# State-space units without arithmetic on GpSimd, the eighth x tile in a buffer of its own, and the gated norm's root on ScalarE

### What is the reference?

```python
xbc = silu(causal_depthwise_conv(xbc, conv_w, conv_b))
xs, bm, cm = split(xbc)                       # 16 heads of 64, 2 groups with state 128
dt = softplus(dt + dt_bias); a = -exp(a_log)
# ssd_chunked, chunks of 128 tokens
a_cs = cumsum(dt * a)                         # within the chunk
L = exp(where(causal, a_cs[l] - a_cs[s], -inf))
y_diag = einsum('lsg,lsge,sgep->lgep', cb, L, xs * dt)
states = einsum('lgk,lge,lgep->gepk', bm, exp(a_cs[-1] - a_cs), xs * dt)
state  = exp(a_cs[-1]) * state + states       # from chunk to chunk
y_off  = einsum('lgk,gepk,lge->lgep', cm, state_before, exp(a_cs))
y = y_diag + y_off + d_skip * xs
y = y * silu(z)
y = y * rsqrt(mean(y * y over the group's 512) + EPS) * ssd_norm_w
```

### What was edited?

Five things are done. (1) In the chunk loop the products for the next state (xcd and the decayed state) move from GpSimd to VectorE. (2) The skip term d_skip * xs is no longer made by GpSimd: TensorE adds it in PSUM with two diagonal matrices per 128 channels, the high and the low bf16 part of d_skip, which VectorE builds once. (3) The decay rows are no longer spread into a block form for one matmul of 512 columns per four heads: four matmuls of 128 columns, each with a selector of its own, read the rows directly. (4) The root of the gated norm is made by ScalarE with logarithm and exponential, not by VectorE with Newton steps. (5) The eighth tile of xp has a buffer of its own, taken from the weight slots, and is loaded with the others; the first tiles of xm are loaded after the eight norms, and the evictions of the first value head wait for later norms' squares. The short corrections of the convolutions stay on GpSimd.

```diff
-BEGIN = "w12w345w6w"
+BEGIN = "w12w345w6w7"
...
-    spread = alloc([8, 4, 128], BF16)
+    SEL = alloc([16, 128], BF16)
     kv2 = at(pos_s, [2, 8, 256], BF16)
-    SEL = alloc([4, 128], BF16)
+    dgh = alloc([8, 128], BF16)
+    dgl = alloc([8, 128], BF16)
...
-    freeq.pop()
-    xst.append(at(slotpos[5], [2048], F32))
-    xst.append(xst[0])
+    xst += [at(slotpos[freeq.pop()], [2048], F32) for _ in range(2)]
...
     def norm_p(c):
...
-        act(xb[c % 2], xs_, AF.Square, scale=2048.0 ** -0.5, accum=ss)
+        squares.append(act(xb[c % 2], xs_, AF.Square, scale=2048.0 ** -0.5, accum=ss))
...
-        if c == 0:
-            last.append(load_x(7, xp, xs_, "pool"))
-            feed(1)
-        if c == 6:
-            freeq.append(5)
+        if c > 5:
+            freeq.append(11 - c)
+            last.append(len(P.recs))
             feed(1)
...
-        if c == 4 or c == 5:
-            load_x(c - 4, xm, xs_, "sp", last)
...
-                v0_chunk(xnP, c, lambda src, c=c: act(vtok_p[0][:, c, :], src, AF.Copy, scale=kdcol(0, c)))
+                def behind(src, c=c):
+                    i = act(vtok_p[0][:, c, :], src, AF.Copy, scale=kdcol(0, c))
+                    P.recs[i]["deps"].add(squares[min(7, c + 1 + (c > 0))])
+
+                v0_chunk(xnP, c, behind)
...
     for c in range(8):
         norm_p(c)
+    for c in range(2):
+        load_x(c, xm, xbuf[c], "sp", last[:1])
...
                 p = bank("L")
-                mm(p, SEL[:, g * 2 + q, :], spread[:, c].rearrange("p j t -> p (j t)"), True, True)
+                for hh in range(4):
+                    h = g * 8 + q * 4 + hh
+                    mm(p[:, hh * 128:(hh + 1) * 128], SEL[:, h, :], asp[:, c * 128:(c + 1) * 128], True, True)
...
-            tt(v3(xD), v3(xt[:, 0:512]), dskc[:, g * 8:(g + 1) * 8].unsqueeze(2).to_broadcast([128, 8, 64]), ALU.mult, "pool")
             tt(v3(t1), v3(pYo), bh(EA, c, g), ALU.mult)
-            tt(t1, t1, xD, ALU.add, "pool")
             pYd = bank("B")
             for t in range(4):
+                cs = slice(t * 128, (t + 1) * 128)
+                mm(pYd[:, cs], xsT[par][:, t, tsl], dgh[:, g * 4 + t, :], True, False)
+                mm(pYd[:, cs], xsT[par][:, t, tsl], dgl[:, g * 4 + t, :], False, False)
                 for hh in (2 * t, 2 * t + 1):
-                    mm(pYd[:, hh * 64:(hh + 1) * 64], M[:, hh, :], xt[:, hh * 64:(hh + 1) * 64], True, True)
+                    mm(pYd[:, hh * 64:(hh + 1) * 64], M[:, hh, :], xt[:, hh * 64:(hh + 1) * 64], False, hh == 2 * t + 1)
             tt(t1, t1, pYd, ALU.add)
             if c < 7:
-                tt(v3(xcd), v3(xt[:, 0:512]), bh(DTDS, c, g), ALU.mult, "pool")
+                tt(v3(xcd), v3(xt[:, 0:512]), bh(DTDS, c, g), ALU.mult)
                 pS = bank("B")
                 mm(pS, xt[:, 512:640], xcd, True, True)
                 Sg = Sst[:, g, :]
-                tt(v3(Sg), v3(Sg), bh(CD, c, g), ALU.mult, "pool")
+                tt(v3(Sg), v3(Sg), bh(CD, c, g), ALU.mult)
                 tt(Sg, Sg, pS, ALU.add)
...
         def fin(c):
-            r = newton(yp["ss"], EPS, 2)
+            r = yp["ss"]
+            act(r, r, AF.Ln, bias=epsc, table="exp")
+            act(r, r, AF.Exp, scale=-0.5, table="exp")
...
-    dma("pool", spread[96:128].rearrange("p c j t -> p (c j t)"), cstb[96:128, B_ROW:B_SEL])
-    a3 = asp.rearrange("p (c t) -> p c t", c=8)
-    for j in range(4):
-        ts(spread[0:96, :, j, :], a3[0:96], hm[0:96, j:j + 1], None, ALU.mult)
+    dma("pool", SEL.rearrange("p h n -> p (h n)"), cstb[:, B_SEL:B_END])
+    for k in range(8):
+        ts(dgh[:, k, :], ident, dskc[:, k:k + 1], None, ALU.mult)
+        stt(dgl[:, k, :], ident, dskc[:, k:k + 1], dgh[:, k, :], ALU.mult, ALU.subtract)
```

More of the change, by code:

```diff
@@ L18 @@
 XW = 1024
-ARENA = 212736
+ARENA = 212480
 NSLOT = 6
@@ L35 @@
 C_NW, C_NMW, C_MIXW, C_CW, C_CB, C_DTB, C_ALOG, C_DSK = 0, 16, 32, 48, 96, 108, 124, 140
-C_KDP, C_KD, C_EPSR, C_FLAG, C_EPS, C_ID, C_SMALL = 156, 188, 192, 196, 197, 204, 332
-C_HM, C_DMASK, C_TRI, C_STRI, C_ONES, C_END = 200, 332, 844, 972, 1100, 1228
-B_ROW, B_SEL, B_END = 0, 4096, 4096 + 512
+C_KDP, C_KD, C_EPSR, C_FLAG, C_EPS, C_ID, C_SMALL = 148, 180, 184, 188, 189, 192, 320
+C_DMASK, C_TRI, C_STRI, C_ONES, C_END = 320, 832, 960, 1088, 1216
+B_ROW, B_SEL, B_END = 0, 1024, 1024 + 2048
 class V:
@@ L539, in act @@
             c += 190.0
-        P.op("act", lambda e: e.activation(out=R(out), in_=R(in_), func=func, **kw), ins, outs, c, lat=0.0, table=table)
+        return P.op("act", lambda e: e.activation(out=R(out), in_=R(in_), func=func, **kw), ins, outs, c, lat=0.0, table=table)
     def dcost(out, two, eng="dve"):
@@ L578, in build_program @@
     pos_s = off[0]
-    spread = alloc([8, 4, 128], BF16)
+    SEL = alloc([16, 128], BF16)
     kv2 = at(pos_s, [2, 8, 256], BF16)
-    SEL = alloc([4, 128], BF16)
+    dgh = alloc([8, 128], BF16)
+    dgl = alloc([8, 128], BF16)
     SM = alloc([8, 8, 16], F32)
-    xD = alloc([512], F32)
+    asp = alloc([1024], BF16)
+    Sst = alloc([2, 512], F32)
     raw = alloc([12, 2, 3], F32)
@@ L586, in build_program @@
     htmp = alloc([12, 3], F32)
-    Sst = alloc([2, 512], F32)
     Sstb = alloc([2, 512], BF16)
@@ L605, in build_program @@
     cw = cv(C_CW, 48).rearrange("p (j c) -> p j c", j=4)
-    cb, dtb, abc, dskc = cv(C_CB, 12), cv(C_DTB, 16), cv(C_ALOG, 16), cv(C_DSK, 16)
-    hm = cv(C_HM, 4)
+    cb, dtb, abc, dskc = cv(C_CB, 12), cv(C_DTB, 16), cv(C_ALOG, 16), cv(C_DSK, 8)
     kdp, kd, epsr, flag, epsc = cv(C_KDP, 32), cv(C_KD, 4), cv(C_EPSR, 4), cv(C_FLAG, 1), cv(C_EPS, 1)
@@ L734, in transpose16 @@
                wv[:, half * 8:half * 8 + 8].unsqueeze(2).to_broadcast([128, 8, 128]), ALU.mult)
-    last = []
+    last, squares = [], []
     def norm_p(c):
@@ L950, in build_program @@
     group0[4]()
+    dma("pool", asp[96:128, :], cstb[96:128, B_ROW:B_ROW + 1024])
     dtP()
@@ L984, in build_program @@
     mid = alloc([1024], BF16)
-    spot(pos_x + 8192)
-    asp = alloc([1024], BF16)
     spot(pos_t)
@@ L1285, in build_program @@
     weave((rest, 0.0, 0.95), (group0[5:6] + group0[7:] + ssdP(1), 0.0, 0.85), ([(lambda c=c: main_in(c)) for c in range(8)], 0.03, 0.85),
-          ([lambda: (dma("pool", SEL.rearrange("p h n -> p (h n)"), cstb[:, B_SEL:B_END]), dtM())], 0.9, 0.9), (prod(0), 0.9, 1.0))
-    dma("pool", spread[96:128].rearrange("p c j t -> p (c j t)"), cstb[96:128, B_ROW:B_SEL])
-    a3 = asp.rearrange("p (c t) -> p c t", c=8)
-    for j in range(4):
-        ts(spread[0:96, :, j, :], a3[0:96], hm[0:96, j:j + 1], None, ALU.mult)
+          ([dtM], 0.9, 0.9), (prod(0), 0.9, 1.0))
+    dma("pool", SEL.rearrange("p h n -> p (h n)"), cstb[:, B_SEL:B_END])
+    for k in range(8):
+        ts(dgh[:, k, :], ident, dskc[:, k:k + 1], None, ALU.mult)
+        stt(dgl[:, k, :], ident, dskc[:, k:k + 1], dgh[:, k, :], ALU.mult, ALU.subtract)
     for i in range(len(units) - 1):
@@ L1453, in _consts @@
     blk, tok = np.arange(16), np.arange(1024) % 128
-    cstb[96:112, B_ROW:B_SEL] = np.tile(np.where(tok[None, :] // 8 < blk[:, None], -30000.0, 0.0), (1, 4))
-    cstb[96:112, B_SEL:B_END] = np.tile(np.arange(128)[None, :] // 8 == blk[:, None], (1, 4))
+    cstb[96:112, B_ROW:B_ROW + 1024] = np.where(tok[None, :] // 8 < blk[:, None], -30000.0, 0.0)
+    cstb[96:112, B_SEL:B_SEL + 2048] = np.tile(np.arange(128)[None, :] // 8 == blk[:, None], (1, 16))
     for h in range(16):
         for r in range(3):
-            cstb[32 * r + h, B_SEL + h // 4 * 128:B_SEL + (h // 4 + 1) * 128] = 1.0
-            cst[32 * r + h, C_HM + h % 4] = 1.0
+            cstb[32 * r + h, B_SEL + h * 128:B_SEL + (h + 1) * 128] = 1.0
     return rope_p, rope_m, cst, cstb
@@ L1507 @@
             (C_MIXW, np.concatenate([rows(ret_norm_w), rows(ssd_norm_w)], 1)), (C_CW, cwp), (C_CB, rows(conv_b)),
-            (C_DTB, bc(dt_bias)), (C_ALOG, bc(a_log)), (C_DSK, bc(d_skip))]
+            (C_DTB, bc(dt_bias)), (C_ALOG, bc(a_log)), (C_DSK, np.repeat(f(d_skip), 64).reshape(8, 128).T)]
     in_maps = []
```

### What does the profiler show before the change?

The page is one execution under the profiler, slowest core; times in us unless marked ns, Lnnn a source line. Parts: engine busy times, 40 slices in busy tenths (PEclk is TensorE's granted clock), DMA queues, the critical chain, the costliest instruction groups (busy, mean ns, idle before and its releaser), DMA issues.

```text
span 1691.2 us, 25498 instructions; the slowest of 8 cores (1687.4 to 1691.2 us)
## 1 busy us (share of the span) xinstructions
PE 1644.6 (97%) x9562; PEld 889.5 (53%) x9562; DVE 710.0 (42%) x1328; ACT 398.3 (24%) x763; POOL 189.2 (11%) x357
## 2 busy tenths in 40 slices
PE   4999999999899999999999999999999999999997
PEld 3887775444467667445444444444444444444443
DVE  4587667777765555547212111221112112111235
ACT  4543224667532222012110001110011100011013
POOL 1121113555400000000000000000000000000000
PEclk9999999999999999999999999999999999999999
DMA  9876424424184154662743545443544443544423
GB/s 229 204 160 126 90 47 73 76 51 74 26 176 73 33 96 79 172 100 39 126 79 57 81 70 100 75 75 51 100 75 75 75 75 63 96 78 79 84 68 157
DMA packets 23002, 154.78 MB, mean 92 GB/s; under 512 B 2560, under 2 KB 2816, under 8 KB 5568
## 3 DMA queue, kind: packets, MB, share of 16 engines
q0 software_dynamic: 17552, 124.66, 41.9%
q1 hardware_dynamic: 5328, 28.48, 4.9%
HBM read 260.54 MB, written 8.39 MB: 159 GB/s over the span
## 4 chain that ended last, share of the span: by engine, by line
PE 93%; DVE 2%; issue 2%; ACT 1%; DMA 1%; POOL 0%; DVEq 0%; ACTq 0%; POOLq 0%
PE psum L519 91%; PE psum L522 2%; DVE arena L549 1%; DMA arena<-w_v 1%; ACT arena L540 1%; DVE arena L558 1%; POOL arena L549 0%; DVE arena L553 0%; ACT L540 0%; DVEq L378 0%; DVEq L397 0%; POOL arena L553 0%; DVE arena L562 0%; ACTq L397 0%; POOLq L397 0%
## 5 line engine op out<-in xcount | busy, mean ns | idle before, releaser
L519 PE MATMUL psum<-arena 128*128 128x512 bf16 (+3 forms) x8826 | 1613.5, 344 | 15.8 <-DVE arena L549 6.5
L519 PEld LDWEIGHTS psum<-arena 128*128 128x128 bf16 x8826 | 844.9, 98 | 760.6 <-issue 28.7
L549 DVE TENSOR_TENSOR arena<-arena 128x512 bf16<-128x512 f32 (+6 forms) x341 | 164.7, 489 | 383.6 <-ACT arena L540 373.7
L540 ACT ACTIVATE arena<-psum 128x512 f32<-128x512 f32 (+4 forms) x234 | 130.6, 567 | 792.4 <-PE psum L519 771.0
L549 DVE TENSOR_TENSOR arena<-arena,psum 128x512 f32<-128x512 f32 x190 | 129.9, 686 | 375.2 <-PE psum L519 366.9
L540 ACT ACTIVATE arena<-arena 128x512 bf16<-128x512 f32 (+3 forms) x207 | 151.7, 744 | 377.6 <-DVE arena L549 200.2
L549 DVE TENSOR_TENSOR arena<-psum,arena 128x512 f32<-128x512 f32 (+5 forms) x251 | 176.4, 728 | 116.0 <-PE psum L519 93.6
L558 DVE SCALAR_TENSOR_TENSOR arena<-psum,arena 128x511 f32<-128x511 f32 (+2 forms) x164 | 111.5, 693 | 41.0 <-ACT arena L540 34.8
L540 ACT ACTIVATE arena<-psum,arena 128x128 f32<-128x128 f32 (+3 forms) x212 | 90.4, 540 | 101.2 <-PE psum L519 68.1
L549 POOL TENSOR_TENSOR arena<-arena 128x1 f32<-128x1 f32 (+4 forms) x128 | 88.8, 701 | 80.9 <-ACT arena L540 44.4
L558 DVE SCALAR_TENSOR_TENSOR arena<-arena 128x2 f32<-128x2 f32 (+3 forms) x191 | 70.6, 375 | 16.9 <-ACT arena L540 2.1
(11 more groups left out here) (20 smaller groups left out, 38.0 us busy)
## 6 DMA issues: line engine op xcount, KB each, us to landing
arena<-w_up POOLq DMA_DIRECT2D x32, 1024.0 KB, 10.9
arena<-w_down POOLq DMA_DIRECT2D x32, 1024.0 KB, 9.1
arena<-w_ret POOLq DMA_DIRECT2D x22, 1024.0 KB, 10.8
arena<-xm SPq DMA_DIRECT2D x16, 1024.0 KB, 10.3
arena<-w_xs POOLq DMA_DIRECT2D x8, 1024.0 KB, 13.1
arena<-w_out POOLq DMA_DIRECT2D x8, 1024.0 KB, 10.2
arena<-xp POOLq DMA_DIRECT2D x7, 1024.0 KB, 26.4
y<-arena SPq DMA_DIRECT2D x14, 512.0 KB, 2.7
```

The costliest lines, as they stand in the source:

```text
L519: P.op("pe", lambda e: e.matmul(R(out), lhsT=lhsT, rhs=rhs, start=start, stop=stop), [lhsT, rhs], [out], c, lat=163.0)
L540: P.op("act", lambda e: e.activation(out=R(out), in_=R(in_), func=func, **kw), ins, outs, c, lat=0.0, table=table)
L549: P.op(eng, lambda e: e.tensor_tensor(out=R(out), in0=R(a), in1=R(b), op=op), [a, b], [out], dcost(out, True, eng), lat=0.0)
```

### What were the times without the change?

| what | value |
|---|---|
| time, median of 3 runs | 1692.57 us (1691.65 to 1693.94) |
| profiled execution, its own time | 1692.72 us |
| span of its slowest core | 1691.2 us (all cores 1687.4 to 1691.2) |
| TensorE matmul busy | 1644.6 us, 97% |
| VectorE busy | 710.0 us, 42% |
| ScalarE busy | 398.3 us, 24% |
| GpSimd busy | 189.2 us, 11% |
| chain of waits, share of TensorE | 93% |
| mean DMA rate | 92 GB/s |

### Did it help?

Run time stayed within half a per cent, down by 0.39%.

The changed kernel takes 0.9961 of the time of the kernel before (95% interval 0.995 to 0.9973), about 6.6 us of 1692.57 us. The median of its seven executions is 1687.51 us; medians take in a few disturbed executions, which the ratios here leave out. In the profiled execution the slowest core has a span of 1687.1 us, the other seven 1679.5 to 1683.1 us; before, the eight cores had 1687.4 to 1691.2 us.

A forecast was written before the change was run, and what follows sets the result against it. TensorE was taken as the main limit in the state-space units, idle 13.2 of 230 us: 1692.6 - 10 (idle closed or filled) + 7.4 (new work) - 0.8 (start) = 1689.2 us, range 1681 to 1698.

The forecast's parts named there:

- About 10 of 13.2 us of idle TensorE time is closed or filled: State-space units, 270 to 500 us: of TensorE's 13.2 us idle, waiting for VectorE and ScalarE, about 10 go.
- The rival view: Follow-up rival for TensorE's waits, 240 to 520 us: new skip matmuls only fill them; no chance given.
- The prediction's remark that the skip could run where TensorE idles: State-space units: skip matmuls need no decay factors, so they can run where TensorE idles now.
- The skip costs 7.4 us with the decay steps: Work added on TensorE: 128 skip matmuls at 56 ns, 7.2 us, plus 0.2 us for decay steps.
- The decay steps' 0.2 us: TensorE: four matmuls of 128 columns replace one of 512 per decay step, 32 x 8 ns = 0.2 us.
- The state products on VectorE shorten the loop from state to state by about 1.2 us per chunk: Chunk loop: GpSimd's products of 1171 and 1404 ns take about 690 ns each on VectorE; about 1.2 us shorter.
- The other way: VectorE's queue keeps TensorE waiting, skip matmuls sit before ready work: 1692.6 + 7.4 = 1700 us; chance of slower 0.22.
- VectorE's load stays level: State-space units: VectorE takes on 28 x 0.69 = 19 us of products, loses about 18 us of Newton steps.
- the forecast of 18 us: VectorE's saving from dropping eight Newton roots of eight small operations, about 281 ns each: about 18 us.
- The eighth x tile saves 0.8 us at the start: First norms, 60 to 80 us: the late eighth x costs TensorE at most 0.8 us, which is saved.

### Why was the prediction right in the main?

Main cause: with the products for the state and the skip off GpSimd, TensorE's waits between 240 and 520 us fell from 13.1 to 1.7 us, and about 2.3 us of low TensorE clock behind such waits went with them; 6.7 us for the new skip matmuls were paid out of that. Undone one by one, the state products brought back 3.6 us of the waits, the skip 5.6 us and the root 1.2 us, together 10.4 of the 11.4 us. The sum is -11.4 - 2.3 + 6.7 = -7.0 us; the stretch from the state-space scalars to the output projection became 7.9 us shorter in the mean of the cores (441.5 to 433.6 us), and 0.9 us is not accounted for. The kernel was forecast 3.4 us faster (10 us of waits less, 7.4 us of work more, 0.8 us saved at the start), at 1681 to 1698 us, and is about 6.6 us faster, near 1686 us (0.9961, 0.995 to 0.9973). The direction and the mechanism held; mis-sized were the waits, by 1.4 us, the new work, by 0.7 us, and the start, for which no gain is shown, and the clock was left out. What no run separates is a faster engine from a better order: the program orders all engines' instructions anew after each edit.

- *About 10 of 13.2 us of idle TensorE time is closed or filled.* Closed, and more of it than forecast: 11.4 us of 13.1. The rival view, that the skip matmuls fill time in which TensorE would wait, is wrong: with these matmuls left out the waits were 2.0 us, and the kernel took 1676.65 us, 0.9911 of the kernel before. The prediction's remark that the skip could run where TensorE idles had no effect, since the idle time had gone for another reason and the skip cost 6.7 us in full.
- *The skip costs 7.4 us with the decay steps.* Leaving the skip out saved 6.7 us; the waits were 0.3 us longer then, so its matmuls take about 7.0 us of the 7.2 us forecast for them. The decay steps' 0.2 us were not measured. What the skip on TensorE does in return: with the skip back on GpSimd, 5.6 us of waits came back, and the time was the same (0.9953, 0.9936 to 0.997). As part of the change the move of the skip to TensorE is even at full clock (433.6 us either way for the stretch up to the output projection), not a gain; with the skip on GpSimd six cores lost clock there, 1.6 us in the mean of the eight.
- *The state products on VectorE shorten the loop from state to state by about 1.2 us per chunk.* Right in kind. Alone in the kernel before they brought 3.0 us (0.9982, 0.9972 to 0.9991) and took the waits from 13.1 to 9.8 us; put back on GpSimd in the changed kernel they cost 3.6 us of waits, 5.2 us of the stretch at full clock and about 2.9 us of time, though the intervals of the two times overlap (0.9966 to 0.999 and 0.995 to 0.9973). This is the part with the most effect on the stretch. The 1.2 us per chunk was not measured by itself; the 3.3 us of waits that the two products took away alone are about 0.24 us for each of the 14 steps from chunk to chunk.
- *The other way: VectorE, with the state products in its queue, keeps TensorE waiting as long as before, and the time is 1700 us.* It did not come. With the state products alone moved, VectorE was busy 181 and not 168 of 230 us, and TensorE's waits still fell, to 9.8 us.
- *VectorE's load stays level, since it loses about 18 us of Newton steps.* The load did stay level (168 to 166 us from 270 to 500 us, with 28 products of 685 ns added), and the loss was of the size forecast: the four groups of operations on two columns cost 23.9 us before and 4.1 us after. But only half of that is the root. With the root back on VectorE in the changed kernel these groups cost 14.1 us, 10.0 us more than without it. The other half went because the same small operations are shorter once GpSimd is nearly still, and larger ones became shorter, too. That the forecast of 18 us held is in part luck: the 281 ns that it took for each operation held this lengthening, unnoticed. Groups from 270 to 500 us (operands, count, busy us, mean ns, idle before), in the kernel before:

```profile
L558 DVE SCALAR_TENSOR_TENSOR arena<-arena 128x1024 bf16<-128x1024 f32 x16 | 23.4, 1460 | 0.5 <-issue 0.2
...
L540 ACT ACT_TABLE_LOAD x13 | 16.7, 1283 | 5.0 <-DVE arena L558 4.8
L558 DVE SCALAR_TENSOR_TENSOR arena<-psum,arena 128x511 f32<-128x511 f32 x22 | 16.4, 745 | 10.7 <-ACT arena L540 10.5
...
L549 DVE TENSOR_TENSOR arena<-arena 128x512 f32<-128x512 f32 x16 | 12.7, 791 | 14.1 <-ACT arena L540 13.8 <-DVE arena L549 0.2
...
L558 DVE SCALAR_TENSOR_TENSOR arena<-arena 128x2 f32<-128x2 f32 x40 | 10.3, 259 | 2.2 <-DVE arena L558 0.3 <-DVE arena L549 0.2
```

and in the changed kernel:

```profile
L540 ACT ACT_TABLE_LOAD x23 | 29.5, 1283 | 2.7 <-DVE arena L558 1.4 <-PE psum L519 1.0
...
L549 DVE TENSOR_TENSOR arena<-arena 128x512 f32<-128x512 f32 x30 | 20.1, 684 | 3.9 <-ACT arena L540 3.9
...
L558 DVE SCALAR_TENSOR_TENSOR arena<-arena 128x1024 bf16<-128x1024 f32 x16 | 19.5, 1219 | 0.2
...
L558 DVE SCALAR_TENSOR_TENSOR arena<-psum,arena 128x511 f32<-128x511 f32 x23 | 17.0, 744 | 3.1 <-ACT arena L540 3.1
...
L558 DVE SCALAR_TENSOR_TENSOR arena<-arena 128x2 f32<-128x2 f32 x12 | 1.9, 161 | 1.1
```

The large product with two operands in SBUF fell from 1460 to 1219 ns, the 128x512 one from 791 to 684, while the one that reads PSUM and SBUF stayed at 745 and 744 ns. The one on two columns fell from 259 to 161; with Newton's steps back on VectorE and GpSimd as still as in the changed kernel, 44 of them took 157 ns in the mean. The Trainium skill, SBUF — State Buffer, "Who interferes with whom", says that a VectorE instruction with two SBUF inputs contends with a GpSimd instruction that reads SBUF, and one with at most one SBUF input, outside VectorE's two-port modes, does not; these rows agree with it. The TENSOR_SCALAR on two columns has one SBUF operand and became shorter, too (434 ns before, 179 ns with Newton's steps in the changed kernel); why was not tried. Single operations of the kernel before show that overlap in time decides: the large product that began at 458.03 us, 0.05 us behind a GpSimd product, took 2.10 us; the one that began at 388.89 us, 0.23 us ahead of a GpSimd product, took 1.22 us, and that GpSimd product 2.12 us. By the rows, 16 x 241 ns + 16 x 107 ns + 40 x 102 ns = 9.6 us of VectorE's time before was of this kind in these three groups alone, and the prediction did not name it.

- *Not in the sum: TensorE's clock.* In the kernel before, the granted clock fell behind two of the stretches with waits. Stretches of core 6 (stretch, length, busy us of TensorE's matmuls, its weight loads, VectorE, ScalarE and GpSimd with instructions, then the granted clock, the DMA share and GB/s):

```profile
370.00:375.00 5.00, 3.48 (x30) 1.68 (x29) 2.23 (x9) 4.99 (x19) 1.53 (x7) 1.00 0.76 243
375.00:380.00 5.00, 5.00 (x16) 1.86 (x15) 2.49 (x5) 2.28 (x9) 1.25 (x5) 0.66 0.01 3
450.00:455.00 5.00, 3.28 (x33) 2.26 (x32) 4.66 (x5) 3.58 (x6) 5.00 (x4) 1.00 0.00 0
455.00:460.00 5.00, 3.01 (x25) 2.04 (x22) 4.41 (x6) 2.74 (x6) 3.86 (x5) 1.00 0.19 26
460.00:465.00 5.00, 4.72 (x23) 2.08 (x24) 3.22 (x11) 2.06 (x4) 0.00 (x0) 0.66 1.06 177
```

A mean of 0.66 is a stretch in part at the lower of the two levels, 1.2 GHz, and in part at 2.4 GHz. The first follows a wait of 1.46 us, the second waits of 1.72, 1.38 and 0.89 us. What it costs is seen in two equal runs of sixteen 512-column matmuls of that core (start, length):

```profile
330.94 3.61 PE L519 MATMUL psum<-arena 128*128 128x512 bf16 x16 [0.68 <-DVE arena L549]
...
374.88 5.30 PE L519 MATMUL psum<-arena 128*128 128x512 bf16 x16 [1.46 <-DVE arena L562]
```

3.61 us at full clock, 5.30 us behind the wait, 1.7 us each time. Not every wait lowers the clock: the longest, 1.85 us at 326 us, left it at full speed in all eight cores. Core 1 had the same waits and kept its clock:

```profile
370.00:380.00 10.00, 8.49 (x57) 4.11 (x56) 4.42 (x12) 8.34 (x28) 3.11 (x11) 1.00 0.39 112
460.00:470.00 10.00, 10.00 (x55) 5.12 (x54) 7.75 (x18) 4.37 (x12) 1.86 (x2) 1.00 1.02 215
```

It needed 439.2 us between the state-space scalars and the output projection, and core 6 442.6 us, which is two times 1.7 us. The mean loss over the cores was 441.5 - 439.2 = 2.3 us; in the changed kernel no core lost its clock there, and all eight needed 433.6 us.

- *The eighth x tile saves 0.8 us at the start.* Not shown. With the old start put back the kernel took 0.9957 (0.9943 to 0.997), no more than with the new one, and up to the state-space scalars the kernel before and the changed one both needed 257.8 us, in the mean of the cores of one execution each. Whether it gains more is open: three kernels with the old start needed 257.1 to 257.8 us up to there, and the four with the new start and one part of the state-space units undone or left out 255.1 to 255.8 us, so about 2 us may be there in executions in which the first xm tile comes in time. In the profiled execution of the changed kernel the slowest core lost time there, 263.4 us against 258.4 before, along this piece of its chain of waits (start, length):

```profile
50.04 18.18 DMA arena<-w_ret
...
68.46 0.33 SPq L509
...
68.98 15.52 DMA arena<-xm
```

The first xm tile is asked for only once a weight slab has landed, took 15.5 us here (the slab 18.2 us), and TensorE then waited 5.5 us for scalars queued behind the norm of that tile. That this is why the changed kernel's executions spread more (1684.7 to 1689.0 us) than those with the old start (1684.2 to 1685.2 us) was not tried, and the kernel without the skip, with the new start, spread little (1676.4 to 1676.7 us).

### What carries over to other kernels?

Before work is given to GpSimd, count what it takes from VectorE: look for a group with two SBUF operands whose mean is longer where GpSimd is busy than where it is still, and put the operations that carry a state from step to step on the faster engine first. Work added to TensorE to shorten a chain is paid in full unless the waits it could fill are still there when the rest of the change is in, so price it against the waits that it takes away by itself. Time that TensorE waits can cost more than the waits, through the clock behind them.

### What was not expected of the hardware?

Waits alike in place and size lowered the clock of TensorE in six of the eight cores of one execution and left it at 1.00 in two (439.2 us against up to 442.6 us for the same stretch). In the two pairs of overlapping operations read above, the one that began second became longer: VectorE's (2.10 and not 1.22 us) in one, GpSimd's (2.12 us) in the other.

The root on ScalarE is cheap itself, 16 operations of 251 ns from 270 to 500 us, but ScalarE loads function tables more often: the table loads there rose from 13 to 23, at 1283 ns each, 12.8 us of ScalarE's time; with the root back on VectorE they were 16, so 7 of them, 9.0 us, go with the root. ScalarE had room for it (159 of 230 us busy): with the root back on VectorE the stretch from the state-space scalars to the output projection took 1.9 us longer, not less.
